# Delta stage: only the natural inverse is carried, turned by 128x128 transposes, and the triangular solve is applied behind the products with the state

**Trace summary.** How to read it: one execution, slowest core, us unless ns; L and a number is a source line. 1 busy time by engine, 2 the same in 40 slices (tenths; PEclk the granted TensorE clock), 3 DMA queues, 4 the chain that set the end, 5 groups by cost and what they waited for, 6 DMA issues and landing times. The chain is left out here.

```text
span 1149.6 us, 34868 instructions; the slowest of 8 cores (1120.6 to 1149.6 us)
## 1 busy us (share of the span) xinstructions
PE 1005.9 (88%) x14845; PEld 881.3 (77%) x14848; DVE 657.6 (57%) x1385; ACT 499.3 (43%) x1122; POOL 262.7 (23%) x501
## 2 busy tenths in 40 slices
PE   3689999998999666888888989875989899999994
PEld 2467878778999534787887878763569699999993
DVE  2577584773833543566555666547765566666433
ACT  0346264472324232345455454434563644445332
POOL 0010110110010253645546455303110500000000
PEclk9899999999999885899999999988998788889998
DMA  8677978745344253001101110007605154555532
GB/s 263 228 230 221 265 214 223 213 132 164 106 157 148 58 151 74 9 18 31 27 24 32 31 34 5 4 3 197 193 21 158 48 162 147 148 159 170 165 95 41
DMA packets 69177, 137.00 MB, mean 119 GB/s; under 512 B 11904, under 2 KB 37312, under 8 KB 69024
## 3 DMA queue, kind: packets, MB, share of 16 engines
q1 hardware_dynamic: 65696, 123.83, 37.8%
q10 hardware_dynamic: 2336, 8.46, 2.4%
q0 software_dynamic: 992, 2.50, 0.7%
HBM read 120.92 MB, written 13.95 MB: 117 GB/s over the span
## 5 line engine op out<-in xcount | busy, mean ns | idle before, releaser
L428 PE MATMUL ps_feature<-hT_high,w_in_high 128*128 128x512 f32 (+2 forms) x440 | 151.4, 344 | 5.1 <-DVE hT_low L640 4.2
L429 PE MATMUL ps_feature<-hT_low,w_in_high 128*128 128x512 f32 (+2 forms) x440 | 148.9, 339 | 0.0
L430 PE MATMUL ps_feature<-hT_high,w_in_low 128*128 128x512 f32 (+2 forms) x440 | 148.4, 337 | 0.0
L2735 DVE TENSOR_TENSOR own_w_low<-const_ring,own_w_high 128x1024 fp32r<-128x1024 f32 x74 | 90.9, 1230 | 79.1 <-ACT own_w_high L2657 79.0
L2577 PE MATMUL ps_own<-own_in_high,own_w_high 128*128 128x290 f32 (+1 forms) x416 | 133.0, 320 | 3.5 <-DVE own_in_low L2791 2.8
L2578 PE MATMUL ps_own<-own_in_low,own_w_high 128*128 128x290 f32 (+1 forms) x416 | 130.2, 313 | 0.0
L2579 PE MATMUL ps_own<-own_in_high,own_w_low 128*128 128x290 f32 (+1 forms) x416 | 130.0, 313 | 0.0
L2657 ACT ACTIVATE own_w_high<-const_ring 128x1024 fp32r<-128x1024 f32 x74 | 78.3, 1060 | 96.5 <-PE ps_own L2579 59.0
L509 ACT ACTIVATE w_in_high<-w_in_ring 128x1024 fp32r<-128x1024 f32 (+2 forms) x57 | 56.3, 997 | 97.1 <-DMA w_in_ring<-in_w_in 50.5
L428 PEld LDWEIGHTS ps_feature<-hT_high,w_in_high 128*128 128x128 f32 x440 | 83.7, 190 | 15.3 <-issue 6.1
L2577 PEld LDWEIGHTS ps_own<-own_in_high,own_w_high 128*128 128x128 f32 x416 | 88.7, 213 | 6.7 <-issue 2.4
(11 more groups left out here) (388 smaller groups left out, 2436.0 us busy)
## 6 DMA issues: line engine op xcount, KB each, us to landing
const_ring<-in_w_ada SPq DMA_DIRECT2D x48, 512.0 KB, 7.9
w_in_ring<-in_w_in SPq DMA_DIRECT2D x45, 512.0 KB, 6.8
const_ring<-in_w_gate SPq DMA_DIRECT2D x22, 512.0 KB, 4.1
const_ring<-in_w_up SPq DMA_DIRECT2D x22, 512.0 KB, 4.2
const_ring<-in_w_down SPq DMA_DIRECT2D x22, 512.0 KB, 4.6
x_tile<-in_x_prompt ACTq DMA_DIRECT2D x16, 512.0 KB, 6.0
scratch_convT<-conv_sum SPq DMA_DIRECT2D x18, 256.0 KB, 3.3
d_convT<-scratch_convT SPq DMA_DIRECT2D x33, 128.0 KB, 2.6
```

The costliest lines, as they stand in the source:

```text
L428: pe.matmul(out, high[:, cols], h_high, start=(k == 0), stop=False)
L429: pe.matmul(out, high[:, cols], h_low, start=False, stop=False)
L430: last = pe.matmul(out, low[:, cols], h_high, start=False, stop=(k == DC - 1))
L2735: dve.tensor_tensor(w_low[:, u % SPLIT], w[:, u % RAW], w_high[:, u % SPLIT].bitcast(F32), ALU.subtract).then_inc(s["low_ready"], 1)
```

**Starting point.**

- time, median of 3: 1148.55 us (1148.09 to 1149.62)
- span of the profiled execution, slowest core: 1149.6 us
- spans of the 8 cores: 1120.6 to 1149.6 us
- busy TensorE matmul / VectorE / ScalarE / GpSimd: 88% / 57% / 43% / 23% of the span
- delta stage, first inverse copied of a tile to that of the last (L2364, 17 of them): 455.1 to 733.3 us

**Reference program.**

```python
def gated_delta(q, k, v, g, beta, s0, chunk):
    ...
    gc = jnp.cumsum(g, axis=-1)
    ...
    kb = k * beta
    lower = jnp.where(strict, jnp.einsum("...id,...jd->...ij", kb, k) * decay, 0.0)
    rhs = jnp.concatenate([v * beta, kb * jnp.exp(gc)[..., None]], -1)
    sol = lax.linalg.triangular_solve(lower + jnp.eye(chunk, dtype=F32), rhs,
                                      left_side=True, lower=True, unit_diagonal=True)
    u, w = sol[..., :dv], sol[..., dv:]
    ...
    def step(s, inp):
        q_i, k_i, u_i, w_i, gc_i, a_i = inp
        v_new = u_i - jnp.einsum("bhck,bhkv->bhcv", w_i, s)
        o = (jnp.einsum("bhck,bhkv->bhcv", q_i * jnp.exp(gc_i)[..., None], s)
             + jnp.einsum("bhcs,bhsv->bhcv", a_i, v_new))
        g_last = gc_i[..., -1:]
        s = (s * jnp.exp(g_last)[..., None]
             + jnp.einsum("bhck,bhcv->bhkv", k_i * jnp.exp(g_last - gc_i)[..., None], v_new))
        return s, o
    s, o = lax.scan(step, s0.astype(F32), (q, k, u, w, gc, intra))
```

**Change tried.**

- Of the inverse only X is carried. Its transpose per head, U, is made anew in each level by three 128x128 transposes of TensorE out of X, and copied out of PSUM by ScalarE (levels 0 to 2) or VectorE (levels 3 and 4). The second product of each level and the VectorE additions into X_T are gone.
- The 128x128 transposes bring each head's columns onto its own half of the partitions. So Y and Z are written from and to all four 64x64 quarters of TensorE, and both now lie over two PSUM banks. The added product and the transposes share one pair of banks (`ps_Z`), in the order of `bank_turns`.
- In the last level VectorE adds the identity to Y, and the product gives XT whole, which ScalarE copies out.
- The first X comes from a VectorE transpose in place of 12 matmuls with the identity and a copy.
- Key and value rows come from 6 transposes of 128x128 in place of 24 matmuls of 64x64.
- The scaled keys are transposed in the preparation (`keys_turned`) and multiplied with the state straight away; VectorE adds the scaled values (`rest_of`), and only then is XT applied to the sum, chunk by chunk (`solved(n, c)`, 6 matmuls each).

```diff
-        X_1, X, X_T, Y = (sb(f"d_{n}", [P, 2, H, C]) for n in ("inverse_first", "inverse", "inverse_turning", "LX"))
+        U_1, X, U, Y = (sb(f"d_{n}", [P, 2, H, C]) for n in ("turned_first", "inverse", "turned_by_head", "LX_by_head"))
         XT = sb("d_inverse_T", [P, H, C])
         v_beta, k_beta, k_decay = (K["ring"][:, n * LATE * W:(n + 1) * LATE * W].rearrange("p (l w) -> p l w", l=LATE)
                                    for n in range(3))
-        wT = sb("d_wT", [P, J, P])
-        v_new = sb("d_v_new", [P, W])
+        wT = sb("d_fading_keys_T", [P, LATE, J, P])
+        rest, v_new = sb("d_rest", [P, W]), sb("d_v_new", [P, W])
...
-        ps_V, ps_Y, ps_O = (ps(f"ps_d_{n}", [P, 512]) for n in ("v", "LX", "out"))
-        ps_X, ps_late = ps("ps_d_inverse", [P, 2, 512]), ps("ps_d_late_and_sums", [P, 512])
-        ps_wT = [t[:, 0:J * C].rearrange("p (j t) -> p j t", j=J) for t in (ps_O, ps_late)]
-        small = ps_late[:, W:]
+        ps_V, ps_Y, ps_Z = ps("ps_d_v", [P, 512]), ps("ps_d_LX", [P, 2, 512]), ps("ps_d_added_and_turned", [P, 2, 512])
+        ps_late = ps("ps_d_out_and_sums", [P, 512])
+        ps_T = ps_Z[:, 0, 0:W]
+        ps_O, small = ps_late[:, 0:W], ps_late[:, W:]
...
+        bank_turns = (("turned", 1, 0), ("added", 0, 3), ("turned", 0, 3), ("added", 1, 1), ("turned", 1, 1), ("added", 0, 4),
+                      ("turned", 0, 4), ("added", 1, 2), ("turned", 1, 2), ("added", 0, 5))
+        bank_order = [(what, k + a, l) for k in ROUNDS for what, a, l in bank_turns
+                      if has(k + a, l) and (what == "added" or l < last_level(k + a))]
+        bank_at = {e: i for i, e in enumerate(bank_order)}
...
+                for f in range(2):
+                    for j in range(J):
+                        last = pe.transpose(kv_in_bank(f)[:, j * P:(j + 1) * P], chT[:, slot(n), (f + 1) * J + j, :], K["ident"][:])
+                last.then_inc(s["kv_done"], 1)
+            def keys_turned(n):
+                pe.wait_ge(s["keys_ready"], n + 1)
                 for j in range(J):
-                    for f in range(2):
...
-            def two_banks(event, first, second):
...
...
+            def Y_copied(event):
+                ready, count = ("Y_ready_act", Y_count_act) if event in Y_count_act else ("Y_ready_dve", Y_count_dve)
+                pe.wait_ge(s[ready], count[event])
+            def U_copied(event):
+                ready, count = ("U_ready_act", U_count_act) if event in U_count_act else ("U_ready_dve", U_count_dve)
+                pe.wait_ge(s[ready], count[event])
+            def bank_emptied(event):
+                if bank_at[event]:
+                    what, n, l = bank_order[bank_at[event] - 1]
+                    if what == "turned":
+                        U_copied((n, l))
+                    elif l < last_level(n):
+                        pe.wait_ge(s["X_ready"], X_count[n, l])
+                    else:
+                        pe.wait_ge(s["XT_ready"], n + 1)
+            def turned(n, l):
+                pe.wait_ge(s["X_ready"], X_count[n, l])
+                bank_emptied(("turned", n, l))
+                for j in range(J):
+                    last = pe.transpose(ps_T[:, j * P:(j + 1) * P], X[:, n % 2, 2 * j:2 * j + 2, :].rearrange("p a t -> p (a t)"),
+                                        K["ident"][:])
+                last.then_inc(s["turned"], 1)
...
             def lower_times_inverse(n, l):
                 pe.wait_ge(s["L_ready"], L_count[n, l])
-                pe.wait_ge(s["X_ready0"], X_count[n, l - 1])
-                bank_free("Y_ready", Y_count, (n, l))
-                for i in range(H):
+                pe.wait_ge(s["X_ready"], X_count[n, l - 1])
+                if Y_count[n, l] > 1:
+                    Y_copied(Y_order[Y_count[n, l] - 2])
+                for j in range(J):
                     for c in range(2):
-                        r = rows_of[c]
-                        last = pe.matmul(ps_Y[crossed[c], i * C:(i + 1) * C], L[r, n % 2, l, i, :], X[r, n % 2, i, :],
-                                         start=True, stop=True)
+                        for a in range(2):
+                            r = rows_of[c]
+                            last = pe.matmul(Y_in_banks[rows_of[a], j, c], L[r, n % 2, l, 2 * j + a, :],
+                                             X[r, n % 2, 2 * j + a, :], start=True, stop=True)
                 last.then_inc(s["Y_done"], 1)
             def add_to_inverse(n, l):
                 b = n % 2
...
-            def solved(n):
...
+                Y_copied((n, l))
+                U_copied((n, l - 1))
+                bank_emptied(("added", n, l))
+                for j in range(J):
+                    for c in range(2):
+                        for a in range(2):
+                            r, h = rows_of[a], 2 * j + a
+                            y, u = Y[r, b, 2 * j + c, :], U[r, b, 2 * j + c, :]
+                            lhs, rhs = (u, y) if l < last_level(n) else (y, u)
+                            last = pe.matmul(Z_in_banks[rows_of[c], j, a], lhs, rhs, start=True, stop=True)
+                last.then_inc(s["Z_done"], 1)
+            def solved(n, c):
+                r = rows_of[c]
+                pe.wait_ge(s["XT_ready"], n + 1)
+                pe.wait_ge(s["rest_ready"], 2 * n + c + 1)
                 for h in range(H):
...
+                    last = pe.matmul(ps_V[r, h * HD:(h + 1) * HD], XT[r, h, :], rest[r, h * HD:(h + 1) * HD],
+                                     start=True, stop=True)
+                last.then_inc(s["v_done"], 1)
...
-                    last = pe.matmul(ps_V[r, j * P:(j + 1) * P], wT[:, j, r], state[:, j, :], start=False, stop=True,
-                                     skip_group_check=True)
-                last.then_inc(s["v_done"], 1)
+                    last = pe.matmul(ps_V[r, j * P:(j + 1) * P], wT[:, late(n), j, r], state[:, j, :], start=True, stop=True)
+                last.then_inc(s["KS_done"], 1)
...
-                    first_inverse(k + 1)
-                if exists(k - 1):
-                    solved(k - 1)
+                    turned(k + 1, 0)
+                if solving:
+                    from_state(k - 1, 0)
+                if k == 1:
+                    sample_from_state()
                 if early:
                     lower_times_inverse(k + 1, 1)
                 if 3 in late_levels:
                     add_to_inverse(k, 3)
                 if solving:
-                    from_state(k - 1, 0)
+                    solved(k - 1, 0)
                 if k == 1:
-                    sample_from_state()
+                    solved(0, 0)
+                    solved(0, 1)
                 if preparing:
                     kv_rows(k + 2)
                 if 4 in late_levels:
                     lower_times_inverse(k, 4)
-                if early:
-                    add_to_inverse(k + 1, 1)
+                    turned(k, 3)
                 if solving:
                     into_state(k - 1, 0)
                 if k == 1:
                     sample_intra()
                     sample_into_state(0)
+                if early:
+                    add_to_inverse(k + 1, 1)
+                if preparing:
+                    keys_turned(k + 2)
+                if solving:
+                    from_state(k - 1, 1)
+                if early:
+                    lower_times_inverse(k + 1, 2)
+                    turned(k + 1, 1)
                 if preparing:
                     exponents(k + 2, 0)
-                if early:
-                    lower_times_inverse(k + 1, 2)
                 if solving:
-                    from_state(k - 1, 1)
+                    solved(k - 1, 1)
                 if 4 in late_levels:
                     add_to_inverse(k, 4)
...
                     gate_sums(k + 3)
                 if 5 in late_levels:
                     lower_times_inverse(k, 5)
+                    turned(k, 4)
                 if solving:
                     into_state(k - 1, 1)
                 if preparing:
...
                     products(k + 2, 1)
                 if exists(k + 3):
                     norms(k + 3)
+                if early:
+                    turned(k + 1, 2)
                 if 5 in late_levels:
                     add_to_inverse(k, 5)
...
...
+            def turned_copied(n, l):
+                act.wait_ge(s["turned"], X_order.index((n, l)) + 1)
+                act.activation(rows(U[:, n % 2]), ps_T, ACT.Identity).then_inc(s["U_ready_act"], 1)
             def product_copied(n, l):
                 act.wait_ge(s["Y_done"], Y_count[n, l])
-                act.activation(rows(Y[:, n % 2]), ps_Y[:, 0:W], ACT.Identity).then_inc(s["Y_ready"], 1)
+                act.activation(paired(Y[:, n % 2]), Y_in_banks, ACT.Identity).then_inc(s["Y_ready_act"], 1)
+            def inverse_finished(n):
+                act.wait_ge(s["Z_done"], Y_count[n, last_level(n)])
```

(83 more changed lines are left out.)

107 lines of the change are left out of this document (33 added, 74 removed).

**Forecast.** TensorE was taken to bound the delta stage: 2 to 2.5 us less work a round, less 1.6 us of added waits, nets some 0.7 us over 17 rounds, 12 us, giving 1136 us, range 1106 to 1160 us.

**After the run.** The kernel now needs 7.8% more time.

The kernel with the change takes 1238.0 us (median of 5 runs, 1233.1 to 1240.7) against 1148.1 us for the kernel before: a ratio of 1.078 (95% interval 1.068 to 1.087), slower by 90 us. In the profiled execution of the kernel before, and in three of the five runs of the changed one, the cores of one die took over 1% longer than the other's at a lower mean clock (before: medians of 1139.5 and 1124.7 us); the delta stage of the core shown before is at clock 1.00 from 490 us on all the same. The profiled execution of the changed kernel has a span of 1231.3 us.

What follows compares the result with a forecast made beforehand.

Steps and rivals of the forecast that it cites:

- TensorE sets the pace of the delta stage: Delta stage: TensorE bounds it, busy 42.8 of 50 us; a round of 17.4 us has about 15 us of work.
- The change takes 2 to 2.5 us of work from TensorE in a round: Delta round: savings on Y groups, level products and first inverse, less new transposes and solve, leave 2 to 2.5 us less work.
- three 128x128 transposes at 0.3 us: New transposes for U and keys: six groups of three a round, about 0.3 us each, plus 1.8 us.
- the solve on one quarter of TensorE, less the products of the keys that fall away: Solve in a delta round: about 0.5 us more on one quarter, while w's 0.4 us falls away.
- 0.43 us for twelve products over four quarters: Level products on TensorE: twelve spread over four quarters take 0.43 us, against 0.81 us on two.
- The waits grow by 1.6 us a round: TensorE's waits in a delta round: new stalls of 2.4 us, 1.6 us kept since old waits partly cover them.
- 1 us ahead of the second product with the state: Second product with the state: a 1 us stall behind a U copy, three scalings and an addition on VectorE.
- The one ahead of the last level's product: Shared bank pair of transposes and added products: a stall of 0.9 us ahead of the last level.
- the one at the round's turn: Shared bank pair of transposes and added products: a stall of 0.5 us at the round's turn.
- The clock was left at 1.00: Delta stage: the forecast sums TensorE's work and waits, with no term for a change of its clock.
- The prediction's strongest case against itself: Delta stage: bank turns and longer state chain meet in-order queues; waits grow 3.5 us, round 18.5 us, 1166 us; slower 0.28.

**Why the prediction was wrong.**

It said 1136 us, range 1106 to 1160 us, faster being likeliest. The kernel takes 1238 us against 1148 us. The main cause is TensorE's clock: longer and more waits of TensorE in each round of the delta stage let it fall from 1.00 to 0.81, which costs about 3.1 of the 5.0 us that a steady round grew by; the waits themselves, less the work saved, are the rest.

**TensorE sets the pace of the delta stage: right.** Before, it was busy for about 16.0 us of rounds of 17.4 to 18.4 us, where the prediction had about 15 us of 17.4.

**The change takes 2 to 2.5 us of work from TensorE in a round: wrong in size.** At full clock TensorE is busy for 15.4 us in a round of the changed work (with VectorE's three scalings moved ahead of a copy, TensorE's list being the same, in a round of 18.6 us at clock 1.00) against 16.0 us before: 0.6 us. The prediction put three 128x128 transposes at 0.3 us. They hold the engine for about 0.45 us (608.17 to 608.62 us in the timeline of the changed kernel below, at clock 1.00), and with the keys there are six such groups: some 0.9 us more than forecast, the largest miss in this sum. It put the solve on one quarter of TensorE, less the products of the keys that fall away, at 0.1 us more; six products on one quarter hold the engine for 0.81 us (610.55 to 611.36 us), 1.6 us for both chunks, where the products with keys and values together took about 1.15 us. Its 0.43 us for twelve products over four quarters was read from a row of twelve records, which are six products on two quarters; that twelve over four do take 0.40 us (609.42 to 609.82 us) is luck.

```profile
608.17 0.52 PE L1954 MATMUL ps_d_added_and_turned<-const_ident,d_inverse 128*128 128x128 f32 x3 [0.34 <-ACT d_inverse_T L2204]
608.62 0.87 PE L2014 MATMUL ps_d_v<-d_state,d_fading_keys_T 128*64 128x128 f32 x6
609.42 0.58 PE L1967 MATMUL ps_d_LX<-d_inverse,d_minus_L 64*64 64x64 f32 x24
609.82 0.53 PE L1982 MATMUL ps_d_added_and_turned<-d_LX_by_head,d_turned_by_head 64*64 64x64 f32 x24
610.55 0.88 PE L1990 MATMUL ps_d_v<-d_rest,d_inverse_T 64*64 64x64 f32 x12 [0.21 <-DVE d_rest L2359]
611.36 0.88 PE L1898 MATMUL ps_d_prepared_and_update<-const_ident,d_convT 128*128 128x128 f32 x6
```

**The waits grow by 1.6 us a round: right in kind, too small.** In the steady rounds (the 5th to the 12th) TensorE is idle for 4.4 us in the mean (22.91 - 18.47), against 2.06 us before (17.93 - 15.87): 2.4 us more. The prediction looked for 1 us ahead of the second product with the state, behind the copy and the scalings; 0.81 us is there. But the same copy and scalings also hold back the first product of v into the state, which needs the last scaling, and that wait, 2.14 us, was overlooked. The one ahead of the last level's product was put at 0.9 us and is 0.67 us, the one at the round's turn at 0.5 us and is 0.34 us.

**The clock was left at 1.00: the step that failed.** No term and no rival of the prediction had it, though the kernel before showed 1.00 beside an engine busy for 42.83 of 50 us, and the change was to take work from that engine and add waits. After the change the clock of the stage is 0.81, and this is the largest part of the loss. The same steady rounds tell it: their mean is 17.9 us before and 22.9 us after.

- With only products that nothing reads put into the two longest waits, so that every other engine's list is as in the changed kernel, it took 1.049 of the kernel before in place of 1.078 (1198 us). Its round at clock 1.00 took 19.8 us, with the same lists of the other engines: the clock is about 22.9 - 19.8 = 3.1 us of a round.
- With only VectorE's three scalings moved ahead of its copy of the turned inverse, the kernel took 1.041 of the kernel before (1186 us) and the rounds at full clock 18.6 us: 19.8 - 18.6 = 1.2 us of a round is that order, as a wait.
- With both (1.025, 1167 us), the clock of the steady rounds stayed at 1.00 and the steady rounds took 18.6 us: the 0.7 us left over 17.9 us is what the other new waits cost, less the work saved, at full clock.

So of 5.0 us a round the fallen clock is 3.1 us, the misplaced copy, as a wait, 1.2 us and the rest 0.7 us. A second account by busy time agrees: TensorE is busy for 18.5 us of a steady round at a mean clock of 0.81, and the same work took 15.4 us at 1.00, which makes 3.1 us for the clock; 2.4 us more of idle time, less 0.5 us of work saved (15.9 us in the mean before), makes up the 5.0. These are the slowest cores. In the mean of all eight a steady round grew by 5.8 us, from 17.5 to 23.3 us, and the parts are 3.5, 1.2 and 1.1 us.

**What made the clock fall.** Idle stretches of TensorE have the main part in it: to shorten one of them from 2.14 to 0.75 us, with no work added, raised the stage's clock from 0.81 to 0.87 and brought the ratio from 1.078 to 1.041. The short waits have a part too. Of 14 falls of the clock between 540 and 730 us in the changed kernel, six come behind waits of 0.40 and 0.67 us alone; with products that nothing reads in the two longest waits all falls left in that stretch come behind these two, and with the scalings moved and waits of 0.75, 0.81 and 0.67 us given such products there is none. The form of the work between the waits has a part as well, a smaller one. With 15 of the round's 24 transposes made plain products, which keep TensorE busy for longer, the clock fell behind the two short waits 8 of 55 times on the eight cores, against 46 of 58 in the changed kernel; but behind the wait of 2.14 us it still fell 63 of 64 times, the stage's clock on the profiled core stayed at 0.81, and the ratio rose with the added work to 1.101 (1253 us). One long wait in the old work is not enough for the whole fall: a wait of 1.9 us a round put into the kernel before brought its clock only to 0.94 and its time to 1.030 (1174 us). With it that kernel is idle for 2.6 to 3.5 us in a round; the changed one with its scalings moved is idle for 2.7 to 3.3 us, in waits of 0.82 us at most, and has 0.87. So neither the idle time of a round nor its longest wait sets the clock alone. How the rest divides between the places of the waits, the transpose mode and the thinner work stays open, as no run had the changed kernel's waits with the old work. Open too is how the 0.7 us is shared between the solve behind the state and the bank that transposes and products share; no run took either away.

**The other side's time.** The prediction's strongest case against itself was waits that grow by 3.5 us, a round of 18.5 us and 1166 us. The change alone costs more than that at full clock: its round at 1.00 is 19.8 us, as the waits grew by 2.4 us, less than the case had, and the work saved was 0.5 us and not 2 to 2.5. That the round with the scalings moved is 18.6 us is no proof of the case. The clock, which the case left out as well, makes the rest.

**What to carry to other kernels.**

Where TensorE sets the pace at full clock, a change that makes its work thinner and its waits longer has to be costed at both levels of the clock: here 2.4 us more of idle time in a round came with 3.1 us more of busy time for the same work. Short waits count as well as the longest. Ahead of such a change, follow every engine's list behind a new copy that waits for TensorE, and put whatever TensorE needs next (here three scalings, whose input was there 1.5 us before the first began) ahead of it. Count a group of matmuls by the time to the next group's start, and not by the number of instructions: 96 fewer products of 64x64 and 24 more transposes of 128x128 in a round saved some 0.6 us of 16.

**What the runs showed of the hardware that was not expected.**

- The clock falls although TensorE is never idle for more than 2.14 us at a stretch in a steady round. The fall behind 616 us comes behind one wait of 2.14 us and 1.4 us of work; the one behind 630 us comes behind waits of 0.40 and 0.67 us with 1.6 us of work between them.
- The Trainium skill, in "TensorE: Matmul & The Clock Gate", Part 1, has two levels of the clock, 1.2 and 2.4 GHz, and has the engine's recent activity choose between them. The rows of 2 us in the changed kernel agree: 1.00, 0.66, 0.50, 0.50, 0.64, 1.00 of full clock, behind stretches that were busy for 1.22 and 0.64 of 2 us.
- Behind waits of 0.40 and 0.67 us the clock fell 46 of 58 times with the transposes in transpose mode and 8 of 55 times with them as plain products, which take longer.
- The same idle time can cost different amounts of clock: one wait of 1.9 us a round in the old work left 0.94, four of 0.4 to 0.8 us in the changed work left 0.87, at 2.6 to 3.5 us of idle time in a round in both.
- Work that nothing reads can pay: 42 bf16 products a round brought the ratio from 1.078 to 1.049.
- The clock answers in steps from round to round. In the kernel with the scalings moved, rounds of the same instructions had 0.99 to 1.00 and 18.6 us, or 0.84 and 20.9 us.
